# Which slots an expert's tokens take: list entries four slots apart in place of the first free ones

## The chip, the cores and the metric

One core of a Trainium2 chip runs the whole kernel in one launch. The metric is device time in microseconds (us). Three executions of the kernel before took 2247.76, 2249.0 and 2249.59 us, median 2249.0. The engines are TensorE (PE; PEld is its weight load), VectorE (DVE), ScalarE (ACT), GpSimd (POOL) and SyncE (SP). Data between HBM and the on-chip memory SBUF move on 16 DMA engines; SBUF has 128 partitions.

## The reference, cut to what matters

Two layers of a diffusion backbone: mixers of four kinds, then a mixture of experts. Only the mixture of experts is touched. A router picks 6 of 64 experts for each token; an expert is a gated network of width 256 on rows of 1024 float32 numbers (4096 bytes):

```python
hb = jax.nn.silu(xb @ w_gate[e]) * (xb @ w_up[e])
yb = (hb @ w_down[e]).astype(f32) * wb[:, None]
```

The results of a token's six experts are weighted and added. Layer 0 routes 512 tokens (256 latent, 256 context), layer 1 the 256 latent ones. The order of the tokens inside an expert does not matter to the result.

With the reference's inputs the router gives the 64 experts these numbers of tokens, sorted:

- layer 0: 120, 119, 111, 103, 99, 98, 93, 92, 91, 80, 79, 71, 69, 68, 67, 65, 62, 62, 62, 62, 51, 51, 51, 50, 49, 48, 48, 44, 44, 43, 43, 43, 42, 38, 37, 37, 37, 36, 35, 31, 30, 29, 29, 28, 28, 27, 27, 26, 26, 25, 25, 23, 22, 21, 20, 20, 20, 20, 17, 17, 16, 16, 15, 14 (3072 in all)
- layer 1: 68, 63, 57, 52, 49, 49, 47, 43, 43, 43, 42, 42, 41, 39, 38, 34, 33, 33, 31, 30, 29, 29, 28, 28, 26, 26, 25, 25, 24, 22, 22, 21, 21, 20, 20, 19, 18, 18, 18, 17, 17, 17, 16, 13, 13, 13, 11, 10, 9, 9, 8, 8, 7, 7, 6, 6, 6, 5, 5, 4, 4, 3, 3, 3 (1536 in all)

## The kernel before, in words

**Units.** The experts of a layer are ranked by their number of tokens. The FULL[l] largest (24 in layer 0, 8 in layer 1) are alone in a unit of 128 slots; the rest share units as pairs, 64 slots each, the larger half of them in slots 0 to 63 and the smaller half in 64 to 127 (moe_units, line 34). Layer 0 thus walks 44 units, layer 1 36: three pairs first, two pairs last, and the whole experts spread between the others. A slot is a partition of SBUF.

**The list.** On VectorE, VT holds for each expert (partition) and token (column) a code, or 0 where the token did not choose it. list_round (line 1920) takes the eight largest codes of each expert into LST (max, line 1924) and strikes them out of VT (match_replace, line 1926). Round r fills columns 8r to 8r + 7, so that column s of LST is the token of slot s. Sixteen rounds fill 128 columns: the first eight ahead of the walk, the others in its units 0 and 1. TensorE multiplies LST by a permutation, so that slots lie on partitions and units on columns (lines 1196 and 1197 for the pairs, line 1279 in unit 1 for the whole experts). VectorE turns that into CODI (where a result row goes) and TOKI (which token row comes in; codes_of, lines 1932 and 1934). An empty slot gets an index out of bounds, which moves no row.

**The walk.** For each unit GpSimd issues an indirect DMA that gathers token rows into xg (gather_rows, line 2507) and one that scatters result rows into y_rows in HBM (scatter_rows, line 2512), 128 indices each. TensorE turns the rows around, multiplies by gate and up (`up`, eight steps of 512 columns, a pair's two experts in two strips), turns the result, and multiplies by down; VectorE and ScalarE copy between. The matmul helper records all of this under line 795, the transpose helper under 798.

**The loads.** SyncE loads each expert's three matrices, 1024 KB each (load_unit, lines 584 and 590), in five weight slots taken in turn; a load waits until TensorE has used up the slot's former expert. TensorE's `up` waits for gate and up of its unit, `down` for down. Rows and weights move on the same 16 DMA engines. VectorE's and ScalarE's copies and GpSimd's issues follow TensorE in each unit. What decides the order around the change is this walk, written out by hand; nothing is planned at run time except which expert stands in which unit.

Of the kernel before, what the change touches and what calls it, by code (L numbers as in the profile page):

```python
# [26 lines left out]
CAP = P  # L27
HALF = CAP // 2
# [102 lines left out]
class Steps:  # L131
# [17 lines left out]
    def done(self, engine, step, layer, *at, by=1):  # L149
        name = self.name(engine, step, layer)  # L150
        self.count[name] = self.count.get(name, 0) + by
        key = (engine, step, layer, *at)
        assert key not in self.seen, key
        self.seen[key] = self.count[name]
        return self.sem(name), by
# [31 lines left out]
def build(nc, io, out, known):  # L187

    with ExitStack() as ctx:
        st = Steps(nc, ctx, known)  # L190
        done, after = st.done, st.after
# [23 lines left out]
        bank = [ctx.enter_context(nc.psum_tensor(f'bank{b}', [P, 512], F32)) for b in range(8)]  # L215
# [28 lines left out]
        DZ, at = area(0, NT, 272)  # L244
        GP, at_gdn = area(at, 6, 520)
        x_rows, _ = area(at_gdn, NT, D)
        AV, at = area(at_gdn, NT, 128)
        BV, at = area(at, NT, 256)
# [10 lines left out]
        QAT, at = area(at_qa, 2, T)  # L259
        KAT, at = area(at, T)  # L260
        RW, _ = area(at + T, 2, 768)
        RWH, _ = area(at + T, 4, 384)
        DQT, at = area(at, 2, T)
# [3 lines left out]
        DKT, at = area(at, 2, T)  # L267
        CV, _ = area(at, 6, T)
        PX = [PX3[:, q] for q in range(3)] + [area(at + 512, 512)[0]] + [ring[:, 2 * SLOT + 2048 + 512 * q:2 * SLOT + 2560 + 512 * q] for q in range(4)]
        CQT, at = area(at, 2, T, parts=96)  # L270
        CKT, at = area(at, T)
        KV, at = area(at, NT, 512)
        at_kf = at
        KF, at = area(at_kf, NT * 4, 96)
        PXT, _ = area(at_kf, 4, 512)
        SM, at = area(at, 512)
        NEGM, at = area(at, NT, 16)
        SUMS, at = area(at, NT, 16)
        RINV, at = area(at, NT, 16)
        ESINK, at = area(at, NT, 4)  # L280
        SST, at = area(at, NT, 4)
# [3 lines left out]
        at = at_gdn + 6 * T  # L285
        GQ, at = area(at, NT, 512, parts=64)
        GK, at = area(at, NT, 512, parts=64)
        at_w = at + 8 * NT * 8
        GA, at = area(ARENA - 256, NT, 8)
        GG, at = area(at, NT, 8)  # L290
        GB, at = area(at, NT, 8)
        GC, at = area(at, NT, 8)
        GN, at = area(at, NT, 8)
        GW, _ = area(at, NT * 8)
        GD, at = area(at, NT, 8)
        EG, at = area(at, NT, 8)
        EKD, at = area(at, NT, 8)
# [19 lines left out]
        WK, at = area(0, NT, 6)  # L317
        WS, at = area(at, NT)
        VT, at = (arena[0:NE, at:at + T], at + T)
        LST, at = (arena[0:NE, at:at + T], at + T)  # L320
        LEFT, at = area(at, 1)
        COLS = NE * (T // CAP + 1)
        KEYS, at = area(at, NE, parts=NE)
        PERM, at = area(at, NE, parts=NE)
        RANKC, at = area(at, 8, parts=NE)
        MASK, at = area(at, NT, NE)
        EID, at = area(at, NE, parts=1, dt=I32)
        CODI, at = (arena[:, at:at + COLS].bitcast(I32), at + COLS)
        TOKI, at = (arena[:, at:at + COLS].bitcast(I32), at + COLS)
        cix, at = (arena[:, at:at + 3].bitcast(I32), at + 3)  # L330
        tix, at = (arena[:, at:at + 3].bitcast(I32), at + 3)
        at_sh = at
        HR, _ = area(at_sh, NT, D)
        xg, at = area(at, 3, D)
        SH1, _ = area(at + 2 * T, 2, T)
        SH2, _ = area(at + 4 * T, 2, T)
        xgT, at = area(at, 2, D)
        sg, at = area(at, 2, FF)
        hh, at = area(at, 2, FF)
        hhT, at = area(at, 2, FF)  # L340
        extra_at, fifth_at = ARENA - SLOT, ARENA - 2 * SLOT
        assert at <= fifth_at, (at, fifth_at)
        rstd2_s, at = area(fifth_at, T)
        rstd2_t, at = area(at, T)
        LG, at = area(at, NT, 64)
        CH, at = area(at, NT, 64)
        TOP8, at = area(at, NT * 8, 8)
        GSC, at = area(at, NT, 8)
        GT8, at = area(at, NT, 8)
        GIX, at = area(at, NT, 8, dt=I32)  # L350
        GIF, at = area(at, NT, 8)
        GMK, at = area(at, NT, 8)
        OHG, at = area(at, NT * 4, 8)
        E8, at = area(at, NT, 8)
        EIX, at = area(at, NT, 8, dt=I32)
        EIF, at = area(at, NT, 8)
        OH, at = area(at, NT * 6, 64)
        OH2, at = area(at, NT * 6, 64)
        VC, at = area(at, NT, 64)
        SCORES, at = area(at, T)  # L360
        SHIFT, at = area(at, 2)
# [4 lines left out]
        rows_at, at = area(at_sh, 12, D)  # L366
# [105 lines left out]
        def more_starts(l):  # L472

            n = P * tiles(l)
            return [min(q, n - CAP) for q in range(HALF, n, CAP)]

        def in_slot(l, r):

# [314 lines left out]
        def _(pe):  # L793
            def mm(o, a, b, first=True, last=True):
                return pe.matmul(o, a, b, start=first, stop=last)  # L795
# [62 lines left out]
            for c in range(KD):  # L858
                if c == 7:
                    wait('DVE', 'start.cols', 0, 0)  # L860
                for i in range(NT):
                    last = tr(bank[(c + 1) % 8][:, P * i:P * i + P], x_rows[:, i, P * c:P * c + P])
                last.then_inc(*done('PE', 'start.x', 0, c))

            for l in range(DEPTH):
                n_tok = P * tiles(l)
# [30 lines left out]
                for u in range(UNITS):  # L897
                    if u >= 4:
                        wait(evac_engine(u), 'proj.out', l, u - 4)
                    if u < 6:  # L900
# [4 lines left out]
                        for k in range(KD):  # L905
                            if u == 0:
                                wait('ACT', 'norm1.bias', l, k)
                            last = mm(bank[u % 4][:, 0:n], w[:, k, P * u:P * u + P], hT[:, k, 0:n], k == 0, k == KD - 1)
                        last.then_inc(*done('PE', 'proj.dqkv', l, u))
                    else:  # L910
# [6 lines left out]
                        for x, y in piece_spans(l, pi, i):  # L917
                            for k in range(KD):
                                last = mm(bank[u % 4][:, x:y], hT[:, k, P * i:P * i + P], w[:, k, a + x:a + y], k == 0, k == KD - 1)
# [13 lines left out]
                for k, (src, _, r, _) in enumerate(TR):  # L933
# [19 lines left out]
                    for i in range(NT):  # L953
                        last = tr(bank[(k + 4) % 8][0:r, P * i:P * i + P], src(i))
# [5 lines left out]
                for v in range(8):  # L960
# [5 lines left out]
                    if v < 4:  # L966
                        for q in range(2):
                            last = mm(o[:, 0:384], CQT[:, q, P * i:P * i + P], w[0:96, 384 * q:384 * q + 384], q == 0, q == 1)
                    else:
                        if v == 4:  # L970
                            wait('DVE', 'tr.out', l, 9)
                        last = mm(o[:], CKT[:, P * i:P * i + P], w[:, 768:1280])
                    last.then_inc(*done('PE', 'up.unit', l, v))
                for k, (src, _, r, _) in enumerate(TM):
# [9 lines left out]
                    for i in range(NT):  # L984
                        last = tr(bank[(6 + k) % 8][0:r, P * i:P * i + P], src(i))
# [6 lines left out]
                for step in range(pairs + 3):  # L992
                    for u in (2 * step, 2 * step + 1):
                        if u < 2 * pairs:
                            q, k, _ = attention_map(*unit(u))
# [3 lines left out]
                    for u in turned(step - 2):  # L999
                        if 0 <= u < 2 * pairs:  # L1000
# [7 lines left out]
                            for n in range(len(key_tiles(u // 16))):  # L1008
                                last = tr(bank[4 + t % 2][:, P * n:P * n + P], PX[u % 8][:, P * n:P * n + P])
                            last.then_inc(*done('PE', 'att.pt', l, t))  # L1010
                    for u in turned(step - 3):
                        if 0 <= u < 2 * pairs:
# [7 lines left out]
                            for n, kt in enumerate(kts):  # L1020
                                last = mm(o, PXT[:, t % 4, P * n:P * n + P], attention_map(i, m)[2](kt), n == 0, n == len(kts) - 1)
# [9 lines left out]
                for c in range(2):  # L1031
                    a = slice(64 * c, 64 * c + 64)
                    last = mm(bank[4 * c][:, 32:64].rearrange("p (i n) -> p i n", n=8), ones[a, :], GG[a, :, :])
                last.then_inc(*done('PE', 'gc.unit', l))
                wait('Pool', 'kf.norm', l)
                for n in range(8):
# [3 lines left out]
                    for h in range(4):  # L1040
                        last = tr(bank[turn_bank(n)][0:64, P * h:P * h + P], GT[:, i, 256 * half + 64 * h:256 * half + 64 * h + 64])
                    last.then_inc(*done('PE', 'gq.unit', l, n))

                for s, name in PE_SCAN:
# [5 lines left out]
                    for d in range(2):  # L1050
# [10 lines left out]
                        for h in range(4):  # L1061
                            for c in range(2):
                                a, b = slice(64 * c, 64 * c + 64), slice(64 * h, 64 * h + 64)
                                tok = slice(P * h + 64 * c, P * h + 64 * c + 64)
                                q, k = GQ[:, i, tok], GK[:, i, tok]
                                if name == 'rb':
                                    if h == 0:
                                        last = mm(o[a, 0:256], ones[a, 0:64], w['cum'][a])
                                elif name in ('bt', 'attt', 'qgt'):
                                    last = mm(o[a, b], w[{'bt': 'b', 'attt': 'att', 'qgt': 'qg'}[name]][a, b], C('own')[a])  # L1070
                                elif name == 'u':
                                    last = mm(o[a, b], w['imt'][a, b], w['x2'][a, P * h:P * h + 64])
                                elif name == 'wt':
                                    last = mm(o[a, b], w['x2'][a, P * h + 64:P * h + P], w['imt'][a, b])
                                elif name in ('ws0', 'ws1'):
                                    n = int(name[-1])
                                    if c == half_of(n, d):
                                        last = mm(o[a, b], w['wt'][a, b], state(w, 2 * s + n)[a, b])
                                elif name == 'o':
# [3 lines left out]
                                    last = mm(o[a, b], w['attt'][a, b], w['vnew'][a, b], s == 0 and n == 0, True)  # L1083
                                elif name in ('sn0', 'sn1'):
                                    n = half_of(int(name[-1]), d)
                                    t = slice(64 * n, 64 * n + 64)
                                    last = mm(o[a, b], w['kdec'][t, b], w['vnew'][t, b])
                                elif name in ('x0', 'x2'):
                                    x, y = {'x0': ('z', 'r'), 'x2': ('m2t', 'x0')}[name]
                                    last = mm(o[a, P * h:P * h + P], w[x][a, b], w[y][a, P * h:P * h + P])  # L1090
                                else:
# [5 lines left out]
                                    last = mm(o[a, b], x, y)  # L1097
# [6 lines left out]
                for c in range(KD):  # L1104
                    if c >= 4:
                        wait(evac_engine(c), 'yt.out', l, c - 4)
                    for i in range(tiles(l)):
                        last = tr(bank[c % 4][:, P * i:P * i + P], Y[:, i, P * c:P * c + P])
# [3 lines left out]
                for m in range(KD):  # L1112
# [4 lines left out]
                    for k in range(KD):  # L1117
                        last = mm(bank[4 + m % 4][:, 0:n_tok], w[:, k, P * (m % 4):P * (m % 4) + P], YT[:, k, 0:n_tok], k == 0, k == KD - 1)
# [7 lines left out]
                for k in range(KD):  # L1126
                    wait('ACT', 'norm2.amp', l, k)
                    strip = slice(64 * (k % 2), 64 * (k % 2) + 64)
                    last = mm(bank[4][strip, 0:n_tok], w[:, k, :], hT[:, k, 0:n_tok], k < 2, k >= KD - 2)
# [144 lines left out]
                for u in range(1, n_units + 1):  # L1274
                    if u < n_units:
                        up(u, u % 2, units[u], first_load[u])
                    if u == 1:
                        wait('DVE', 'rt.list', l, CAP // 8 - 1)
                        mm(bank[7][:, 0:full], LST[:, 0:CAP], PERM[:, 0:full]).then_inc(*done('PE', 'rt.rest', l))
                    if u + 1 < n_units:  # L1280
                        gather_turn(u + 1, (u + 1) % RING, (u + 1) % 2, 16 * ((u + 1) // RING) + 16)
                    down(u - 1, (u - 1) % 2, units[u - 1], first_load[u - 1])
                    if u < n_units:
                        inner_turn(u, u % 2)
# [63 lines left out]
        def _(dve):  # L1348
# [57 lines left out]
            for l in range(DEPTH):  # L1406
# [513 lines left out]
                def list_round(r):  # L1920

                    if r > 0:
                        wait('DVE', 'rt.drop', l, r - 1)
                    dve.max(LST[:, 8 * r:8 * r + 8], VT[:, 0:n_tok]).then_inc(*done('DVE', 'rt.list', l, r))
                    wait('DVE', 'rt.list', l, r)
                    dve.match_replace(VT[:, 0:n_tok], LST[:, 8 * r:8 * r + 8], VT[:, 0:n_tok], 0.0).then_inc(*done('DVE', 'rt.drop', l, r))

                full, n_pairs = FULL[l], (NE - FULL[l]) // 2

# [642 lines left out]
```

## Time and profile before

| | us |
|---|---|
| median of three runs | 2249.0 |
| profiled execution, span from first to last instruction | 2259.9 |
| TensorE busy in it | 2068.0 |
| VectorE busy | 680.9 |
| ScalarE busy | 501.6 |
| GpSimd busy | 277.3 |

The profiled execution's own time is its span; what lies around the span is not recorded. It is 10.9 us above the median of the runs. DMA moved 558.58 MB. The granted clock of TensorE averages 0.964 of full speed. In the profile, L795 is line 795 of the kernel; `bank<-ring,arena` means that the tile bank is written from tiles ring and arena; SPq is SyncE's queue, where loads are issued. The expert walk of layer 0 lies about between 654 and 1212 us, that of layer 1 between 1660 and 2212 us.

### The profile page before, as it was taken

The numbers are of one execution on the slowest core, as the hardware profiler recorded it, in microseconds if no ns is written. First come the engines' busy times: TensorE is split into PE (matmuls) and PEld (weight loads), VectorE is DVE, ScalarE is ACT, GpSimd is POOL, SyncE is SP. The second block draws the span as 40 slices with busy tenths as digits, with TensorE's granted clock in tenths as the row PEclk, the third lists the DMA queues.
The fourth block names the chain that finished last, engine by engine and source line by source line (L and its number), as shares of the span: only waits on it lengthen the run. The fifth ranks groups of instructions, "written<-read, shape, count | busy, mean of one in ns | idle before, by whom it ended". The sixth has DMA issues, their size and how long they took to land.

```text
span 2259.9 us, 34268 instructions
## 1 busy us (share of the span) xinstructions
PE 2068.0 (92%) x14092; PEld 1166.2 (52%) x14092; DVE 680.9 (30%) x1548; ACT 501.6 (22%) x1141; POOL 277.3 (12%) x323
## 2 busy tenths in 40 slices
PE   6999999999998999999998998999997888888888
PEld 3445567984443443444444666689763333333334
DVE  2022267652651111111112442666261111111113
ACT  2101265332301111111111212634221111111111
POOL 0030000310111111111110000022011111111110
PEclk9999999999999999999999999999999999999999
DMA  9586410001199999999995411100169999999973
GB/s 392 190 234 235 159 38 1 4 4 61 52 385 425 422 414 390 403 375 366 400 381 244 187 37 38 38 2 4 62 285 401 419 386 390 405 401 398 397 327 134
DMA packets 136122, 558.58 MB, mean 247 GB/s; under 512 B 27424, under 2 KB 60925, under 8 KB 85917
## 3 DMA queue, kind: packets, MB, share of 16 engines
q1 hardware_dynamic: 109757, 494.74, 54.4%
q0 software_dynamic: 24192, 38.54, 4.9%
q10 hardware_dynamic: 2016, 23.07, 2.5%
q8 instruction: 115, 1.88, 0.3%
q14 instruction: 42, 0.34, 0.0%
HBM read 556.26 MB, written 46.14 MB: 267 GB/s over the span
## 4 chain that ended last, share of the span: by engine, by line
PE 60%; DMA 27%; DVE 5%; SPq 2%; ACT 2%; issue 2%; ACTq 0%; DVEq 0%; POOLq 0%
PE bank L795 56%; DMA ring<-in_moe_w_up 16%; DMA arena<-in_moe_w_up 8%; PE bank L798 4%; DMA ring<-in_w_ada 1%; DMA ring<-y_rows 1%; SPq L584 1%; DVE arena L1358 1%; ACT arena L2053 1%; DMA arena<-y_rows 1%; DVE h_t L1358 1%; ACT L2053 1%; SPq L572 1%; DVE h_t L1361 0%; DVE ring L1358 0%
## 5 line engine op out<-in xcount | busy, mean ns | idle before, releaser
L795 PE MATMUL bank<-ring,arena 128*64 128x512 f32 (+4 forms) x2688 | 715.5, 520 | 72.9 <-DMA ring<-in_moe_w_up 55.0
L795 PE MATMUL bank<-arena 64*64 64x64 f32 (+6 forms) x5676 | 699.3, 322 | 50.8 <-DMA ring<-in_moe_w_up 20.0
L795 PEld LDWEIGHTS bank<-arena 64*64 64x64 f32 (+3 forms) x5676 | 354.6, 147 | 262.1 <-issue 238.3
L795 PEld LDWEIGHTS bank<-ring,arena 128*64 128x64 f32 (+3 forms) x2688 | 269.8, 151 | 346.5 <-issue 334.5
L2050 ACT ACTIVATE arena<-bank 128x256 f32<-128x256 f32 (+6 forms) x478 | 215.1, 461 | 561.5 <-PE bank L795 387.4
L1358 DVE TENSOR_TENSOR arena<-arena,bank 128x256 f32<-128x256 f32 (+2 forms) x112 | 47.7, 426 | 714.7 <-ACT arena L2053 692.9
L798 PEld LDWEIGHTS bank<-cst,arena 128*128 128x128 f32 (+2 forms) x1214 | 156.8, 176 | 133.3 <-issue 113.0
L795 PE MATMUL bank<-ring,h_t 128*128 128x384 f32 (+5 forms) x704 | 192.4, 430 | 0.0
L798 PE MATMUL bank<-cst,arena 128*128 128x128 f32 (+2 forms) x1214 | 184.4, 288 | 8.3 <-ACT arena L2050 4.2
L2512 POOL DMA_INDIRECT y_rows<-h_t,arena x80 | 80.1, 1002 | 882.8 <-DVE h_t L1976 882.8
L2053 ACT ACTIVATE arena<-bank 128x256 f32<-128x256 f32 (+1 forms) x86 | 33.4, 388 | 686.5 <-PE bank L795 686.5
L795 PEld LDWEIGHTS bank<-ring,h_t 128*128 128x128 f32 x704 | 117.9, 192 | 61.1 <-issue 1.9
L795 PE MATMUL bank<-h_t,ring 128*128 128x512 f32 (+4 forms) x416 | 136.2, 490 | 0.8 <-ACT h_t L2053 0.8
L1976 DVE COPY h_t<-bank 128x512 f32<-128x512 f32 x80 | 55.3, 692 | 228.0 <-PE bank L795 228.0
L795 PE MATMUL bank<-arena,ring 64*64 64x64 f32 (+2 forms) x576 | 114.9, 370 | 1.9 <-ACT arena L2050 1.4
L2050 ACT ACTIVATE h_t<-bank 128x512 f32<-128x512 f32 (+1 forms) x86 | 50.1, 582 | 241.8 <-PE bank L795 241.8
L795 PEld LDWEIGHTS bank<-h_t,ring 128*128 128x128 f32 (+1 forms) x416 | 70.8, 187 | 58.8 <-issue 54.3
L795 PE MATMUL bank<-cst 128*128 128x512 f32 x204 | 97.5, 628 | 0.0
L2507 POOL DMA_INDIRECT arena<-h_rows,arena x80 | 81.7, 1022 | 110.3 <-DVE arena L1934 58.7
L795 PEld LDWEIGHTS bank<-arena,ring 128*128 128x128 f32 (+1 forms) x576 | 69.9, 167 | 44.4 <-issue 37.1
L1475 DVE COPY arena<-bank 128x128 f32<-128x128 f32 (+5 forms) x38 | 11.2, 335 | 190.6 <-PE bank L795 190.6
L795 PEld LDWEIGHTS bank<-cst 128*128 128x128 f32 x204 | 39.2, 199 | 45.1 <-issue 44.8
(192 smaller groups left out, 1350.4 us busy)
## 6 DMA issues: line engine op xcount, KB each, us to landing
ring<-in_moe_w_gate SPq DMA_DIRECT2D x78, 1024.0 KB, 14.7
ring<-in_moe_w_up SPq DMA_DIRECT2D x78, 1024.0 KB, 23.4
ring<-in_moe_w_down SPq DMA_DIRECT2D x78, 1024.0 KB, 20.0
arena<-in_moe_w_gate SPq DMA_DIRECT2D x50, 1024.0 KB, 15.2
arena<-in_moe_w_up SPq DMA_DIRECT2D x50, 1024.0 KB, 23.3
arena<-in_moe_w_down SPq DMA_DIRECT2D x50, 1024.0 KB, 18.4
ring<-in_w_ada SPq DMA_DIRECT2D x52, 576.0 KB, 5.1
ring<-in_w_in SPq DMA_DIRECT2D x12, 1152.0 KB, 11.3
```

The source lines that it names most:

```text
L572: e = sp.value_load(EID[0:1, r:r + 1], min_val=0, max_val=NE - 1)
L584: sp.dma_start(gu[:, g], at_e[m][g].rearrange("(p k) n -> p k n", k=KD)).then_inc(st.sem(f'gu{n % SLOTS}_loaded'), 16)
L795: return pe.matmul(o, a, b, start=first, stop=last)
L798: return pe.transpose(o, a, ident[0:a.shape[0], 0:a.shape[0]])
L1358: return dve.tensor_tensor(o, a, b, op)
L1475: last = dve.tensor_copy(*piece_views(dst, to, bank[u % 4], at_, n, i))
L1976: dve.tensor_copy(yy[:, r, 0:512], bank[4][:]).then_inc(m_sem(l, 'yy_dve'), 1)
L2050: return act.activation(dst, src, ACT.Copy, scale=factor)
L2053: return act.activation(o, a, f, **kw)
L2507: pool.indirect_dma_start(xg[:, u % RING, :], None, h2_rows, bass.IndirectOffsetOnAxis(ap=TOKI[:, q:q + 1], axis=0), bounds_check=last_tok ...
L2512: pool.indirect_dma_start(y_rows, bass.IndirectOffsetOnAxis(ap=CODI[:, q:q + 1], axis=0), yy[:, u % RING, :], None, bounds_check=last_code ...
```

## The change

A round's eight entries no longer go to eight neighbouring columns of LST but to eight columns four apart: round r starts at column HALF * (r // 8) + 32 * (r % 2) + (r % 8) // 2. Rounds 0 and 1 take columns 0, 4, ... 28 and 32, 36, ... 60, rounds 2 and 3 columns 1, 5, ... and 33, 37, ..., and so on; after eight rounds columns 0 to 63 are full, as before. For whole experts the 128 columns are put on partitions in four blocks of 32, the second and third block exchanged: columns 0 to 31 on partitions 0 to 31, columns 64 to 95 on 32 to 63, columns 32 to 63 on 64 to 95, and columns 96 to 127 on 96 to 127. Pairs keep their two multiplications.

```diff
+        def list_slots(r):
+
+            at = HALF * (r // 8) + 32 * (r % 2) + r % 8 // 2
+            return LST[:, at:at + 29:4]
...
                     if u == 1:
                         wait('DVE', 'rt.list', l, CAP // 8 - 1)
-                        mm(bank[7][:, 0:full], LST[:, 0:CAP], PERM[:, 0:full]).then_inc(*done('PE', 'rt.rest', l))
+                        for h, q in ((0, 0), (0, 1), (1, 0), (1, 1)):
+                            at, to = HALF * q + 32 * h, HALF * h + 32 * q
+                            last = mm(bank[7][to:to + 32, 0:full], LST[:, at:at + 32], PERM[:, 0:full])
+                        last.then_inc(*done('PE', 'rt.rest', l))
...
-                    dve.max(LST[:, 8 * r:8 * r + 8], VT[:, 0:n_tok]).then_inc(*done('DVE', 'rt.list', l, r))
+                    dve.max(list_slots(r), VT[:, 0:n_tok]).then_inc(*done('DVE', 'rt.list', l, r))
                     wait('DVE', 'rt.list', l, r)
-                    dve.match_replace(VT[:, 0:n_tok], LST[:, 8 * r:8 * r + 8], VT[:, 0:n_tok], 0.0).then_inc(*done('DVE', 'rt.drop', l, r))
+                    dve.match_replace(VT[:, 0:n_tok], list_slots(r), VT[:, 0:n_tok], 0.0).then_inc(*done('DVE', 'rt.drop', l, r))
```

HALF is 64, CAP 128, `full` is FULL[l].

## Rows read from the trace of the kernel before

**Rows 1.** The page: the span, and GB/s in 40 slices of it.
```profile
span 2259.9 us, 34268 instructions
...
GB/s 392 190 234 235 159 38 1 4 4 61 52 385 425 422 414 390 403 375 366 400 381 244 187 37 38 38 2 4 62 285 401 419 386 390 405 401 398 397 327 134
```

**Rows 2.** The page: the chain that ended last, by line.
```profile
PE bank L795 56%; DMA ring<-in_moe_w_up 16%; DMA arena<-in_moe_w_up 8%; PE bank L798 4%; DMA ring<-in_w_ada 1%; DMA ring<-y_rows 1%; SPq L584 1%; DVE arena L1358 1%; ACT arena L2053 1%; DMA arena<-y_rows 1%; DVE h_t L1358 1%; ACT L2053 1%; 
```

**Rows 3.** Stretches: us; busy PE, PEld, DVE, ACT, POOL; clock, DMA share, GB/s.
```profile
654.00:845.00 191.00, 178.84 (x680) 78.66 (x680) 32.09 (x59) 27.01 (x60) 29.43 (x29) 0.96 1.01 418
845.00:1206.00 361.00, 341.14 (x1232) 151.51 (x1230) 50.40 (x84) 51.76 (x112) 54.75 (x54) 0.97 0.91 370
1654.00:1780.00 126.00, 106.23 (x464) 51.61 (x464) 34.33 (x97) 12.49 (x27) 15.67 (x16) 0.93 0.96 395
1780.00:2206.00 426.00, 370.72 (x1512) 154.01 (x1510) 52.36 (x87) 54.04 (x117) 56.45 (x56) 0.94 0.94 386
```

**Rows 4.** DMA queues, layer 0's walk (660 to 1212): packets, MB, share of 16 engines.
```profile
GB/s 383 422 425 426 425 424 423 424 415 424 408 426 401 424 405 366 425 332 412 417 381 420 299 415 385 403 393 335 414 313 417 404 357 424 339 418 359 407 191 20
...
q1 hardware_dynamic: 25655, 186.72, 82.0%
q0 software_dynamic: 12096, 24.09, 11.2%
```

**Rows 5.** DMA queues, layer 1's walk (1660 to 2212).
```profile
GB/s 419 425 427 404 425 351 413 414 423 426 384 310 420 421 426 296 412 425 421 357 417 420 426 371 380 423 426 414 331 420 426 422 316 422 422 425 420 423 193 9
...
q1 hardware_dynamic: 27618, 201.09, 87.5%
q0 software_dynamic: 10224, 12.52, 6.2%
```

**Rows 6.** SyncE's queue in time order: the first expert load of each layer.
```profile
617.91 0.36 SPq L584 DMA_DIRECT2D arena<-in_moe_w_gate  x1
...
1657.80 0.37 SPq L584 DMA_DIRECT2D arena<-in_moe_w_gate  x1
```

**Rows 7.** The chain in time order (start, us): first up of layer 0, last up loads.
```profile
654.38 7.42 PE bank L795 x34
...
1171.49 24.01 DMA ring<-in_moe_w_up
...
2169.50 22.94 DMA ring<-in_moe_w_up
```

**Rows 8.** TensorE's waits in layer 0's walk: total us, times, longest.
```profile
PE bank L795 <- DMA ring<-in_moe_w_up: 24.7, 9, 6.8
PE bank L795 <- DMA arena<-in_moe_w_up: 7.0, 6, 3.3
```

**Rows 9.** TensorE's waits in layer 1's walk.
```profile
PE bank L795 <- DMA ring<-in_moe_w_up: 50.3, 17, 7.0
PE bank L795 <- DMA arena<-in_moe_w_up: 21.0, 9, 4.3
PE bank L795 <- DVE arena L1924: 2.2, 1, 2.2
```

**Rows 10.** TensorE in time order: an up after a stall, two unstalled, the last.
```profile
942.16 10.00 PE L795 MATMUL bank<-arena 128*64 128x512 f32 x32 [3.30 <-DMA arena<-in_moe_w_up]
...
956.75 7.03 PE L795 MATMUL bank<-ring,arena 128*128 128x512 f32 x16
...
968.52 7.03 PE L795 MATMUL bank<-ring,arena 128*128 128x512 f32 x16
...
1195.64 7.09 PE L795 MATMUL bank<-ring,arena 128*64 128x512 f32 x32 [3.70 <-DMA ring<-in_moe_w_up]
```

**Rows 11.** SyncE's queue waiting in layer 0's walk.
```profile
SPq L590 <- PE bank L795: 321.0, 40, 16.1
```

**Rows 12.** List: the code matmul of 128 columns, a pair's two, the value loads.
```profile
661.39 0.40 PE L795 MATMUL bank<-arena 64*128 64x24 f32 x2
...
1664.20 0.30 PE L795 MATMUL bank<-arena 64*64 64x28 f32 x4 [2.16 <-DVE arena L1924]
...
L1926 DVE MATCH_VALUE_LOAD arena<-arena x16: 83/83/83, 1657.4 to 1691.1; 64x8 f32 x16
```

## The prediction

> **What bounds the kernel now.** I read the page first: the span, the moved bytes in 40 slices and the chain that ended last. The bytes stand near 400 GB/s in two long stretches, the expert walks of the two layers, and the chain names the expert weights' up load (ring and arena) for 24% of the span and TensorE for 60% [rows 1, 2]. So the change, which touches only which slot a token takes in those walks, acts where DMA and TensorE take turns.
>
> Next the table by stretches. In layer 0 the first 191 us run at a DMA share of 1.01 and 418 GB/s, the last 361 us at 0.91 and 370; layer 1 runs at 0.96 and 0.94 [rows 3]. A share of 1.01 is thus what 16 full engines read. Lower means that some of the 16 are idle while, by the chain, TensorE waits for loads. Two things can do this: loads held back until a weight slot is free, or unequal engines, since a load has landed only when its last engine is done.
>
> The queues of each walk price what an engine does. Queue 0 (the gathers and scatters) moved 24.09 MB in 12096 packets in 11.2% of 16 engines x 552 us = 989 us in layer 0, and 12.52 MB in 10224 packets in 6.2% = 548 us in layer 1 [rows 4, 5]. With rows of 4096 B that is 5881 rows and 6215 small packets, and 3057 and 7167. Two equations, two unknowns: **a row keeps an engine 0.159 us, a small packet 0.0085 us**. An empty slot thus still makes a packet, a cheap one. Queue 1 moved 201.09 MB in 87.5% [rows 5], 26.0 GB/s per engine; the 192 weight loads of 1 MiB in a layer are 12.58 MB per engine, 484 us.
>
> Which engine serves which slot no row says, so I try three patterns against the time there was. The reference's routing (token counts in the section on the reference) puts, with slots filled from 0, so many rows in each slot; each is moved twice, gathered and scattered, by the same engine as I assume. If four neighbouring slots, and the four that lie 32 further on, share an engine, the fullest engine has 331 rows in layer 0 and the emptiest 25; in layer 1 208 and 0. Fullest: 484 + 2 x 331 x 0.159 = 589 us, and 484 + 66 + 1 (160 empty slots) = 551; divided by the 1.01, 583 and 546. Eight neighbouring slots per engine: 352 and 288 rows, 590 and 570 us. Slots dealt one by one, modulo 16: 221 and 131 rows, 548 and 521.
>
> The time there was: layer 0's loads start at 617.9 and the last up load lands at 1171.5 + 24.0 = 1195.5; two of 192 loads (5 us) follow: 583 us. Layer 1: 1657.8 to 2192.4 and 5 us, 540 us [rows 6, 7]. Blocks of four fit both within 1%; eights would need 30 us more than layer 1 had, and the round leaves 35 and 19 us unexplained. So I hold that **the fullest engine bounds both walks**.
>
> **The change, part by part.** Nothing is moved between queues and no instruction waits for anything new. (1) The list. Every round's eight entries go to eight slots four apart, the next round's to the other 32. In blocks of four, the eight entries of a round fall on eight engines. Experts with 128 slots get their four 32-blocks interleaved, so that their first 64 tokens lie half on the lower and half on the upper 64 partitions. Adding up again: the fullest engine falls to 234 rows in layer 0 (emptiest 151) and 150 in layer 1 (46). Pairs keep the larger expert below, so lower engines stay fuller.
>
> Layer 0: 97 rows fewer, each twice, at 0.159 - 0.0085: 29.2 us; layer 1: 58 rows, 17.5 us. By the 1.01: 28.9 and 17.3.
>
> What is late next? In layer 1, nothing: a unit costs TensorE 11.77 us (one up to the next, unstalled) [rows 10], 36 units 424 us, far under 540, and it waits 50.3 + 21.0 us for up loads [rows 9], so 16 to 17 of the 17.3 arrive; I take 16. In layer 0, TensorE: its first up is at 654.4, its last at 1195.6 [rows 7, 10], 541 us for 43 steps that need 43 x 11.77 = 506. Only 35 us can come back, in stalls (24.7 + 7.0 us [rows 8]) and in ups after a stall, which run 10.0 us instead of 7.1 [rows 10], while the granted clock of the two stretches averages 0.96 and 0.97, partly the lower of its levels, 1.2 of 2.4 GHz [rows 3]. The engines' new end, 583 - 29 = 554 us, puts the last up at 1167; TensorE's floor is 1160.5. With two limits 6 us apart and five weight slots between them neither runs at its floor: I take two thirds, 20 us; bounds 8 (the stalls of the late stretch stay) and 29.
>
> What a transfer can reach is the hinge. The pieces show slices of 426 GB/s in both walks, repeatedly [rows 4, 5], so equal engines can have it. The Trainium skill, page "DMA: Bandwidth & Descriptors", section "Where 436 GB/s comes from", says that for transfers between HBM and SBUF the HBM side, some 358 GB/s per core, binds. By that rule engines made equal would gain nothing and the sum would be 0; layer 1's walk, 201.09 + 12.52 MB, would by itself take 597 us, where the trace has 552 [rows 5]. The trace decides, and the sum is kept.
>
> (2) Four matmuls of 32 columns in place of one of 128, once a layer. Before, 0.40 us [rows 12]; the nearest narrow form is 0.30 us for two, so 0.6: plus 0.2 us. It stands in unit 1, ahead of a load wait of up to 6.8 us [rows 8] that hides it: 0. Uncovered 0.4 us for both layers. Behind it the second codes stay on VectorE, needed only from unit 3 on. (3) Strided writes and loads of eight entries. Value loads cost 0.08 us, 16 a layer [rows 12]; no row shows a stride. Below: 0, as eight entries can hardly get cheaper; above: the load doubled, 1.3 us per layer, of which only the first half lies ahead of the walk. I take 0, the number of entries being the same; layer 1's TensorE waits 2.2 us for the list's end [rows 9], so up to 0.7 us could show.
>
> Sum: 20 + 16 = **36 us**. The profiled span, 2259.9 us, is 10.9 above the median 2249.0 of the runs; nothing outside the span is known. 2259.9 becomes 2224, the median **2213 us**.
>
> **The rivals.** *Slots hold the loads.* The load queue waited 321 us in layer 0 for TensorE to free slots [rows 11], and single slices fall to 299 GB/s [rows 4]. If the loads come as late as their slots, layer 0 gives back nothing but its first stalls and layer 1 about two thirds: 5 + 12 = 17 us, 2232. Against it: TensorE frees slots late because it waits for loads itself, and the fullest engine's sum leaves no idle time. Chance 0.14.
>
> *A slow engine inherits the rows.* Engines that now carry few rows get more; the one with slots 28 to 31 of the lower half has 86 rows in layer 1 and gets 119, 31 under the new fullest. If it is slower on the weights by more than 31 x 2 x 0.15 / 484 = 1.9%, it ends last; before, that took 122 rows, 7.6%. At 5% it eats 15 us per layer: 2249 - 14 - 2 = 2233. The fit within 1% speaks neither way below 6%. The Trainium skill, same page, section "Latency and other measured facts", calls DMA engines 7 and 15 usually slower than the rest, without a size. No row here shows single engines. Chance 0.04.
>
> *Dealt one by one.* With slots modulo 16, entries four apart pile up: the first 16 of a list hit four engines, and the fullest goes from 221 to 307 and from 131 to 220 rows. Layer 1 then needs (484 + 70 + 1) / 1.01 = 550 us where it had 540; it decides from 193 rows on. If the 19 us it now loses elsewhere stay, it is 89 x 2 x 0.15 = 27 us: 2276; with layer 0's 26, 2302. Against it: the misfit above, 35 and 19 us. Chance 0.05, slower.
>
> *It does nothing*: something unseen in both walks, reads of HBM perhaps, sets 583 and 540. The fit would be chance twice. 0.05, at 2249.
>
> **How the numbers follow.** The forecast, gains of 24 to 46 us (8 + 16 to 29 + 17), 2203 to 2225, has 0.70; more than that 0.02. The range leaves out the two cases at and above 2249, gains over 48 us, and half of the slots' case beyond 2236: 2201 to 2236. A measurement tells apart about 0.2%, 4.5 us: faster 0.70 + 0.02 + 0.14 + 0.04 = 0.90, same 0.05, slower 0.05.
>
> **What would show it.** Right: in the late stretch of layer 0 and in layer 1 the share rises toward 0.97 with over 395 GB/s, median landing of up loads falls, queue 0 keeps its rows and small packets, TensorE's stalls in layer 0 halve, layer 1's walk shortens by about 16 us and layer 0's by 20. Wrong: layer 1 unchanged (the pattern is not the fours), layer 0 unchanged with layer 1 faster (slots or TensorE), a share falling below 0.9 with both longer (one by one), or a list phase longer by microseconds.

## The result, and the profile after

The change takes 2196.65 us (median of 4 runs, 2196.13 to 2200.43), the kernel before 2248.86 on the same occasion: ratio 0.9768, 95% interval 0.9756 to 0.9780, a gain of 52 us where 36 were forecast and 48 was the end of the range.

The page of the change: span, moved bytes in 40 slices, and the chain by line (the numbers of lines grow by 5 to 8).

```profile
span 2195.2 us, 34292 instructions
...
GB/s 391 185 277 230 163 39 1 4 4 62 38 361 419 424 424 423 421 413 415 417 400 264 159 35 39 39 3 4 63 266 409 424 416 411 413 406 414 420 343 138
...
PE bank L800 63%; DMA ring<-in_moe_w_up 15%; PE bank L803 5%; DMA arena<-in_moe_w_up 2%; DMA ring<-y_rows 1%; DVE arena L1366 1%; DVE h_t L1366 1%; ACT arena L2061 1%; ACT L2061 1%; DMA arena<-y_rows 1%; DMA ring<-in_w_ada 1%; SPq L589 1%; 
```

Against [rows 1, 2] the up loads fall from 24% of the chain to 17%, and the second half of layer 0's walk moves 400 to 421 GB/s where it moved 366 to 403.

The stretches, cut like [rows 3] (columns as there): layer 0's first 191 us and the rest, layer 1's first 126 us and the rest.

```profile
642.00:833.00 191.00, 180.67 (x692) 79.46 (x693) 32.41 (x59) 27.20 (x59) 29.42 (x29) 0.97 1.01 421
833.00:1163.00 330.00, 327.04 (x1226) 147.03 (x1224) 49.83 (x83) 51.32 (x111) 54.73 (x54) 1.00 0.98 403
1610.00:1736.00 126.00, 108.28 (x479) 51.62 (x478) 34.66 (x95) 13.37 (x29) 15.37 (x16) 0.95 0.98 402
1736.00:2142.00 406.00, 362.62 (x1496) 150.21 (x1494) 51.63 (x86) 53.17 (x115) 56.08 (x57) 0.95 0.97 402
```

Read the last three numbers of each. The first 191 us have hardly changed, and layer 1 goes from a DMA share of 0.94 to 0.97. Layer 0's late stretch rises from 0.91 to 0.98, TensorE is busy 327 of its 330 us, and its granted clock is 1.00 of full speed, 2.4 GHz throughout, where it was 0.97. The queues of layer 1 from its first load to its last scatter:

```profile
q1 hardware_dynamic: 27648, 201.34, 90.3%
q0 software_dynamic: 10224, 12.52, 6.5%
```

Queue 0 has the packets and bytes of [rows 5] to the digit: as many rows and as many empty slots as before; by the counts of the experiments below they stand on other engines. TensorE's waits in the two walks, first layer 0 (648 to 1170), then layer 1 (1613 to 2147), and SyncE's wait in layer 0:

```profile
PE bank L800 <- DMA ring<-in_moe_w_up: 9.9, 4, 5.9
PE bank L800 <- DMA arena<-in_moe_w_up: 3.2, 4, 1.7
...
PE bank L800 <- DMA ring<-in_moe_w_up: 41.5, 14, 5.2
PE bank L800 <- DMA arena<-in_moe_w_up: 15.7, 7, 4.0
...
SPq L595 <- PE bank L800: 324.7, 41, 14.4
```

In layer 0, 31.7 us of waits [rows 8] become 13.1; in layer 1, 71.3 [rows 9] become 57.2. The load queue waits for slots as long as before ([rows 11], 321.0).

**Where the time came from.** A walk's length is read from GpSimd's scatters, the first and the last of each layer (start, us). The kernel before:

```profile
667.92 1.02 POOL L2512 DMA_INDIRECT y_rows<-h_t,arena  x1 [2.25 <-DVE h_t L1976]
...
1212.17 0.97 POOL L2512 DMA_INDIRECT y_rows<-h_t,arena  x1 [3.65 <-DVE h_t L1976]
...
1701.87 1.00 POOL L2512 DMA_INDIRECT y_rows<-h_t,arena  x1 [2.27 <-DVE h_t L1976]
...
2210.80 0.98 POOL L2512 DMA_INDIRECT y_rows<-h_t,arena  x1 [3.64 <-DVE h_t L1976]
```

and the change:

```profile
655.53 1.02 POOL L2520 DMA_INDIRECT y_rows<-h_t,arena  x1 [2.25 <-DVE h_t L1984]
...
1169.18 0.98 POOL L2520 DMA_INDIRECT y_rows<-h_t,arena  x1 [3.65 <-DVE h_t L1984]
...
1657.21 1.00 POOL L2520 DMA_INDIRECT y_rows<-h_t,arena  x1 [2.26 <-DVE h_t L1984]
...
2146.27 0.98 POOL L2520 DMA_INDIRECT y_rows<-h_t,arena  x1 [3.64 <-DVE h_t L1984]
```

Layer 0's walk goes from 544.25 to 513.65 us, 30.6 less; layer 1's from 508.93 to 489.06, 19.9 less; the stretch between the walks from 489.70 to 488.03, 1.7 less. That is 52.1 us, and the medians differ by 52.2. The two spans differ by 12.6 us more, and 12.4 of that lie ahead of layer 0's first scatter (667.9 against 655.5), where the change has touched nothing: the profiled execution of before was that much slower there.

### The profile page after: what moved, and what is told of

Same layout as the page of the kernel before. It is cut to its first block, busy times and chain, and to the rows that moved or that the text cites. A ratio compares the mean times of both kernels' runs of the same rounds, so it can differ in the third digit from the quotient of the medians.

```text
span 2195.2 us, 34292 instructions
## 1 busy us (share of the span) xinstructions
PE 2041.1 (93%) x14104; PEld 1156.1 (53%) x14104; DVE 681.9 (31%) x1548; ACT 501.6 (23%) x1141; POOL 277.1 (13%) x323
## 4 chain that ended last, share of the span: by engine, by line
PE 68%; DMA 20%; DVE 6%; ACT 2%; issue 2%; SPq 2%; ACTq 0%; DVEq 0%; POOLq 0%
PE bank L800 63%; DMA ring<-in_moe_w_up 15%; PE bank L803 5%; DMA arena<-in_moe_w_up 2%; DMA ring<-y_rows 1%; DVE arena L1366 1%; DVE h_t L1366 1%; ACT arena L2061 1%; ACT L2061 1%; DMA arena<-y_rows 1%; DMA ring<-in_w_ada 1%; SPq L589 1%; DVE ring L1366 1%; DVE h_t L1369 1%; ACT arena L2058 0%
## 5 line engine op out<-in xcount | busy, mean ns | idle before, releaser
L800 PE MATMUL bank<-ring,arena 128*64 128x512 f32 (+4 forms) x2688 | 701.4, 511 | 51.1 <-DMA ring<-in_moe_w_up 38.2
L800 PE MATMUL bank<-arena 64*64 64x64 f32 (+6 forms) x5688 | 687.7, 319 | 39.9 <-DMA ring<-in_moe_w_up 13.2
L800 PEld LDWEIGHTS bank<-arena 64*64 64x64 f32 (+4 forms) x5688 | 351.0, 147 | 246.1 <-issue 222.3
L1369 DVE SCALAR_TENSOR_TENSOR x_t<-bank,mod,x_t 128x256 f32<-128x256 f32 (+1 forms) x96 | 34.4, 411 | 90.5 <-PE bank L800 90.5
```

The costliest lines, as they stand in the source:

```text
L1369: return dve.scalar_tensor_tensor(out=o, in0=a, scalar=s, in1=b, op0=op0, op1=op1)
```

## The experiments

"Rows" is the number of token rows on the fullest engine, with four neighbouring slots and the four 32 further on sharing an engine. Walks are first to last scatter in the profiled execution, in us; differences in the text are taken before rounding. Two profiles of one arrangement differ by up to 1.3 us in a walk. Each ratio is to the kernel before, run beside it on the same chip (its medians were 2248.9 us beside the change, then 2256.6, 2257.2 and 2258.9).

| run | rows, layer 0 / 1 | walk 0 | walk 1 | ratio, 95% interval |
|---|---|---|---|---|
| before | 331 / 208 | 544.3 | 508.9 | 1 |
| the change | 234 / 150 | 513.7 | 489.1 | 0.9768 (0.9756 to 0.9780) |
| the change again | 234 / 150 | 513.7 | 490.1 | 0.9769 (0.9753 to 0.9786) |
| list step alone | 293 / 176 | 532.9 | 497.2 | 0.9916 (0.9893 to 0.9939) |
| whole experts alone | 295 / 180 | 533.5 | 498.9 | 0.9896 (0.9876 to 0.9916) |
| crowded on purpose | 352 / 288 | 550.5 | 533.9 | 1.0154 (1.0132 to 1.0176) |
| pairs turned over | 214 / 115 | 509.5 | 479.0 | 0.9733 (0.9711 to 0.9755) |
| pairs turned over, again | 214 / 115 | 509.8 | 477.8 | 0.9723 (0.9711 to 0.9736) |
| layer 0 alone | 234 / 208 | 513.1 | 508.1 | 0.9850 (0.9824 to 0.9875) |

**The two halves of the change.** The list step alone:

```diff
-                        for h, q in ((0, 0), (0, 1), (1, 0), (1, 1)):
-                            at, to = HALF * q + 32 * h, HALF * h + 32 * q
-                            last = mm(bank[7][to:to + 32, 0:full], LST[:, at:at + 32], PERM[:, 0:full])
-                        last.then_inc(*done('PE', 'rt.rest', l))
+                        mm(bank[7][:, 0:full], LST[:, 0:CAP], PERM[:, 0:full]).then_inc(*done('PE', 'rt.rest', l))
```

> The step-of-four list is kept, but whole experts put their columns straight on partitions again (their first 64 tokens all on the lower 64). Fullest engine (slots in blocks of four): layer 0 has 293 rows where before had 331 and the change 234, layer 1 has 176 where before had 208 and the change 150. Rows times 2 x 0.1505 us: 11.4 + 9.6 = 21 us under the kernel before, so about 2228. If the engines serve eight neighbouring slots each, the fullest has 303 and 188 rows as with the whole change, and nothing is lost against it: about 2197. If TensorE takes part of layer 0, the gain is smaller than 21.

The exchange of blocks for whole experts alone, put into the kernel before:

```diff
-                        mm(bank[7][:, 0:full], LST[:, 0:CAP], PERM[:, 0:full]).then_inc(*done('PE', 'rt.rest', l))
+                        for h, q in ((0, 0), (0, 1), (1, 0), (1, 1)):
+                            at, to = HALF * q + 32 * h, HALF * h + 32 * q
+                            last = mm(bank[7][to:to + 32, 0:full], LST[:, at:at + 32], PERM[:, 0:full])
+                        last.then_inc(*done('PE', 'rt.rest', l))
```

> The opposite part alone: the list is filled from the first column up as before, and only the whole experts' second and third block of 32 columns are exchanged on their way to the partitions. Blocks of four: fullest engine 295 rows in layer 0 (36 fewer than before) and 180 in layer 1 (28 fewer): 10.8 + 8.4 = 19 us under before, about 2230. Eight neighbouring slots per engine: 352 and 288 rows as before, no change, 2249.

Measured: the step takes 11.3 us from walk 0 and 11.7 from walk 1 (expected 11.4 and 9.6), the exchange 10.7 and 10.1 (10.8 and 8.4). Each half has the price of its rows, in each layer, and together they bring more than their sum in layer 0 (30.6 against 22), because a fullest engine is a maximum: with one half alone another group of slots stays full. Engines of eight neighbouring slots are excluded, since by them the exchange would have brought nothing. So is a mere imbalance between the lower and the upper 64 slots: in layer 1 the list step alone leaves the lower half its 1258 rows, and the walk still loses 11.7 us.

**Crowding on purpose.** From the change, with whole experts straight as in the first diff:

```diff
-            at = HALF * (r // 8) + 32 * (r % 2) + r % 8 // 2
-            return LST[:, at:at + 29:4]
+            at = HALF * (r // 8) + 32 * (r % 2) + 8 * (r % 8 // 2)
+            return LST[:, at:at + 8]
```

> The list is filled on purpose so that it crowds engines: slots 0 to 7, then 32 to 39, then 8 to 15, and so on; whole experts straight. Blocks of four (0 to 3 with 32 to 35 on one engine): the fullest has 352 rows in layer 0 (21 more than before) and 288 in layer 1 (80 more): 6 + 24 = 30 us slower than before, about 2279, nearly all of it in layer 1. Eight neighbouring slots per engine: 352 and 288 rows before and here, no change, 2249. Slots modulo 16: 236 and 146 rows where before has 221 and 131, 9 us slower at most. If loads held by weight slots set the time and not the engines, no change.

The walks grow by 6.2 and 24.9 us. Layer 1's first and last scatter:

```profile
1704.02 1.00 POOL L2517 DMA_INDIRECT y_rows<-h_t,arena  x1 [2.26 <-DVE h_t L1981]
...
2237.89 0.97 POOL L2517 DMA_INDIRECT y_rows<-h_t,arena  x1 [3.65 <-DVE h_t L1981]
```

A chance fit of the kernel before is thereby out: a list order that only the blocks of four call bad is bad by the amount they give. The late stretch of layer 1 in it, and its queues, show how an engine that is too full looks in a profile:

```profile
1774.00:2230.00 456.00, 384.46 (x1530) 159.18 (x1531) 52.77 (x88) 54.14 (x118) 58.31 (x58) 0.93 0.89 369
```

```profile
GB/s 284 421 429 384 414 358 410 425 423 424 315 370 423 423 378 301 425 424 418 252 426 422 425 251 413 420 425 257 336 425 426 378 274 423 424 423 341 423 66 12
```

TensorE waits, yet the DMA share is only 0.89, and slices at 425 GB/s alternate with slices at 252. I read this so: most engines are through with the loads issued, a few are not, and the next loads wait for a slot that TensorE can't free; the dips that looked like slots holding the loads would then be the fullest engine's trace. No row shows single engines; what is shown is that the walk grows with the rows of the fullest one. The Trainium skill, page "DMA: Bandwidth & Descriptors", section "The descriptor swizzle", gives this pattern for a transfer over 128 partitions: engine = 8 times the partition's half plus the three bits above its lowest two. It speaks of plain transfers; these runs agree with its grouping for an indirect DMA's 128 indices (which engine has which number they don't show). Gather and scatter were not tried apart, but a row of the fullest engine costs 0.31 to 0.32 us (worked out below), near the two moves at 0.159 of the prediction and not one, so both seem to follow it.

**Pairs turned over.** Of the pairs every second one puts its larger expert into the upper 64 slots:

```diff
-    pairs = [(full + j, full + n + j) for j in range(n)]
+    pairs = [(full + j, full + n + j)[::1 - 2 * (j % 2)] for j in range(n)]
...
-    return moe_units(l)[u][0]
+    return min(moe_units(l)[u])
...
-                mm(bank[0][0:HALF, P:P + n_pairs], LST[:, 0:HALF], PERM[:, full:full + n_pairs])
-                mm(bank[0][HALF:P, P:P + n_pairs], LST[:, 0:HALF], PERM[:, full + n_pairs:NE])
+                for h in range(2):
+                    for j in range(2):
+                        at = full + n_pairs * (h ^ j) + j
+                        mm(bank[0][HALF * h:HALF * h + HALF, P + j:P + n_pairs:2], LST[:, 0:HALF], PERM[:, at:at + n_pairs - j:2])
```

> The change, and on top of it every second pair puts its larger expert in the upper 64 slots, so that the upper eight engines share the load. Fullest engine: layer 0 has 214 rows where the change has 234, layer 1 has 115 where it has 150. Fullest engine alone: 6.0 + 10.5 = 16.5 us under the change, about 2180. If layer 0 is now at TensorE's own pace, only layer 1 gains: 10.5 us, about 2186. If engines no longer bind in either layer: 2197.

> The change itself once more, beside the next run on one chip. If the fullest engine bounds both walks: ratio near 0.977 as first measured.

> Every second pair turned over, once more, now beside the change on one chip. Fullest engine, with TensorE taking the last third of layer 0's part: 4 + 10.5 = 14.5 us under the change, a ratio of 0.970 to before. If it is no better than the change: the two ratios' intervals overlap.

On one chip the change took 2202.1 us (2201.7 to 2212.6) and this version 2193.6 (2188.9 to 2197.4): 8.5 us better, and the intervals of the two ratios, 0.9753 to 0.9786 and 0.9711 to 0.9736, do not touch. It beats both kernels. The four scatters of its second profile, and layer 1's late stretch:

```profile
659.25 1.02 POOL L2522 DMA_INDIRECT y_rows<-h_t,arena  x1 [2.24 <-DVE h_t L1986]
...
1169.07 0.97 POOL L2522 DMA_INDIRECT y_rows<-h_t,arena  x1 [3.65 <-DVE h_t L1986]
...
1660.39 1.00 POOL L2522 DMA_INDIRECT y_rows<-h_t,arena  x1 [2.26 <-DVE h_t L1986]
...
2138.15 0.97 POOL L2522 DMA_INDIRECT y_rows<-h_t,arena  x1 [3.64 <-DVE h_t L1986]
```

```profile
1740.00:2134.00 394.00, 354.96 (x1480) 147.59 (x1478) 51.64 (x86) 53.19 (x115) 54.80 (x55) 0.97 0.99 412
```

Beside the change's second profile walk 1 falls by 12.3 us (10.5 expected) and walk 0 by 3.9, not by the 6.0 of its rows: here TensorE begins to take its part. The stretch between the walks was 3.2 us longer than in that profile, which I can't explain; over the profiles of all runs it varies from 485.4 to 491.3 us.

**TensorE as the second limit.** Matmuls whose result nobody reads, in every unit but the first, in the change and in the kernel before:

```diff
                     if u < n_units:
                         inner_turn(u, u % 2)
+                        stay_busy(6, 2)
```

> The change, with two matmuls of 512 columns more in every unit after the first (0.86 us each unit, results not used): 37 us more of TensorE in layer 0's walk and 30 in layer 1's. Theory: in layer 0 the change brought the engines' limit down to TensorE's own pace (43 units of 11.7 us are 503 us, its walk from first to last scatter is 514), so that 26 to 37 us of the 37 show; in layer 1 TensorE waits for loads and nearly nothing shows, 0 to 4 us. Sum: 2223 to 2238. Rival, loads still bound layer 0 too: under 10 us in all.

> The same two matmuls in every unit of the kernel before. Theory: the fullest engine bounds layer 0's walk (544 us from first to last scatter; TensorE with the addition needs 503 + 37 = 540), so the addition fills TensorE's stalls and shows far less than with the change: 5 to 18 us in layer 0, 0 to 4 in layer 1. Rival, layer 0 before was set by TensorE and the slots it frees: 26 to 37 us, as with the change.

Ratios 1.0054 (1.0033 to 1.0076) and 1.0127 (1.0112 to 1.0142), both beyond what was expected. The expectation's own size was wrong: a float32 matmul of 512 columns stands as two in the trace, so that 74 us were added to layer 0, not 37. Walk 0 then takes 573.7 us in the one and 573.5 in the other: TensorE's need is some 577 (503 + 74), both run at its pace, and the slots no longer matter, while walk 1 keeps the difference (491.5 and 508.7). With one matmul, the 0.86 us a unit that were meant:

> The runs with two added matmuls a unit showed 1.72 us of TensorE each, not 0.86 (a float32 matmul of 512 columns is two of 0.43), so that both kernels met TensorE's pace in layer 0. One matmul a unit is the 0.86 us meant: layer 0 needs 503 + 37 = 540 us of TensorE from first to last scatter, where the change has 514. Theory (layer 0 of the change stands at TensorE's pace within some 11 us): its walk grows by 26 to 32 us; layer 1's by 0 to 2. About 2226 to 2231 against 2197.

> The same in the kernel before, whose layer 0 takes 544 us where TensorE with the addition needs 540. Theory (the fullest engine's rows set 544): the walk grows by 3 to 12 us, as two limits 4 us apart add a little; layer 1's by 0. If the two limits simply take turns, the walk grows by nearly the whole 37.

Ratios 0.9886 (0.9860 to 0.9911) and 1.0013 (0.9998 to 1.0027). First and last scatter of layer 0, the change with it:

```profile
666.37 1.02 POOL L2521 DMA_INDIRECT y_rows<-h_t,arena  x1 [2.25 <-DVE h_t L1985]
...
1204.90 0.97 POOL L2521 DMA_INDIRECT y_rows<-h_t,arena  x1 [3.91 <-DVE h_t L1985]
```

and the kernel before with it, with its stretches and TensorE's waits there:

```profile
663.02 1.02 POOL L2513 DMA_INDIRECT y_rows<-h_t,arena  x1 [2.25 <-DVE h_t L1977]
...
1208.17 0.97 POOL L2513 DMA_INDIRECT y_rows<-h_t,arena  x1 [3.90 <-DVE h_t L1977]
```

```profile
655.00:846.00 191.00, 186.01 (x692) 81.00 (x689) 26.96 (x47) 26.95 (x58) 29.35 (x29) 0.98 1.00 416
846.00:1203.00 357.00, 352.45 (x1285) 155.88 (x1283) 50.54 (x84) 52.20 (x113) 54.61 (x54) 1.00 0.91 369
```

```profile
PE bank L795 <- DMA ring<-in_moe_w_up: 7.8, 5, 4.5
PE bank L795 <- DMA arena<-in_moe_w_up: 1.6, 1, 1.6
```

The change's walk grows by 24.9 us (26 to 32 expected), from 513.65 to 538.53; TensorE's need was put at 540, a little high, as this walk shows. The walk of before grows by 0.9 us (3 to 12 expected), from 544.25 to 545.15, although some 37 us of TensorE were added: they went into its stalls (31.7 us before, 9.4 now) and into a full clock (1.00 in the late stretch against 0.97). The runs' ratio allows 0 to 6 us, far from the 37 of two limits that take turns. Look at the DMA share, 0.91 and 369 GB/s, as in [rows 3]: nothing about the transfers has changed. So two limits about 6 us apart (544 and 538.5) cost 1 us in this trace, and the walk takes the larger of the two.

**Layer 0 alone.** Layer 1 keeps the straight list and straight blocks:

```diff
-        def list_slots(r):
+        def list_slots(l, r):
+
+            if l > 0:
+                return LST[:, 8 * r:8 * r + 8]
...
                             at, to = HALF * q + 32 * h, HALF * h + 32 * q
+                            if l > 0:
+                                to = at
```

> The change in layer 0 alone; layer 1 fills its slots from the first up and puts whole experts straight. If the two layers' gains are their own: layer 0 gives 30.9 us as in the trace of the change, layer 1 nothing, ratio about 0.986. Had layer 0 given the 20 us that were forecast, 0.991.

Walk 0 is 513.1 us, as with the whole change; walk 1 508.1, as before. 0.9850 of 2249 is 34 us (28 to 40), which includes the 30.9 expected (30.6 by the scatters of the change) and not the 20 of the forecast.

## Why the prediction missed its range

**What held.** The price of a row, the pattern of four, the fullest engine as the bound of both walks, and the counts of rows: with them all six arrangements of slots come out in order, layer by layer. In layer 1 the walk follows the rows from 115 to 288 along one line, (533.9 - 477.8) / 173 = 0.324 us per row of the fullest engine, in layer 0 from 234 to 352, (550.49 - 513.65) / 118 = 0.312. Direction and place were right, and the small parts were as small as forecast: the four narrow matmuls took 0.25 us where the one had 0.38 (both in layer 1, the first line is before), cheaper than the 0.6 I took them for; the strided value load takes 87 to 91 ns instead of 83 [rows 12], the list's maximum 554 in the median instead of 546:

```profile
1695.38 0.38 PE L795 MATMUL bank<-arena 64*128 64x8 f32 x2
...
1650.86 0.25 PE L800 MATMUL bank<-arena 64*32 64x8 f32 x8
```

```profile
L1932 DVE MAX8 arena<-arena x32: 410/554/694, 604.7 to 1645.8; 64x8 f32<-64x512 f32 x16, 64x8 f32<-64x256 f32 x16
...
L1934 DVE MATCH_VALUE_LOAD arena<-arena x32: 87/89/91, 605.4 to 1646.3; 64x8 f32 x32
```

**The step that failed** is layer 0's term: "With two limits 6 us apart and five weight slots between them neither runs at its floor: I take two thirds, 20 us". Nothing was taken off: 30.6 us arrived, the engines' whole 28.9 and a little more. The sentence assumed that limits so close wear each other down. The run with one added matmul in the kernel before shows 0.9 us of that in its trace; with the pairs turned over, where the rows put the engines' limit still nearer to TensorE's, walk 0 fell 2 us short of its rows. The change's own late stretch shows how the two share the walk. Three units without a stall (starts of their ups):

```profile
1117.54 7.03 PE L800 MATMUL bank<-ring,arena 128*128 128x512 f32 x16
...
1129.31 7.03 PE L800 MATMUL bank<-arena 128*128 128x512 f32 x16
...
1152.65 7.09 PE L800 MATMUL bank<-ring,arena 128*64 128x512 f32 x32
```

From the first to the last of these are three units in 35.1 us, 11.7 each, the 503 us that the experiments used for 43. The early stretch is bound by full engines (share 1.01, before and after), the late one by TensorE (busy 327 of 330 us); each limit rules its own part. The prediction had both numbers, an up at 1167 by the engines and 1160.5 by TensorE; the larger of them, with no discount, is the forecast it should have made for layer 0: 29. That this comes near 30.6 shows the size for this walk; that the larger limit is a rule for walks whose parts are bound differently is not shown. A reading beside it was too general, that ups after a stall run 10.0 us instead of 7.1: the fourth line of [rows 10] stands behind a wait of 3.70 us and took 7.09.

**The smaller miss** is layer 1's term, 16 where 19.9 came: 1.3 us were cut from 17.3 for no reason that a row gave, and the price per row was a little low, 0.30 (0.1505 twice, over 1.01) against the 0.324 of the line. The same line gives 18.8 for 58 rows. Layer 0 has 10.6 of the missing 16 us, layer 1 3.9, and 1.7 lie between the walks, within what profiles vary by. The range failed with the terms: its end of 48 was the sum of the two full terms and a little, and 0.02 was left for more, while neither the price per row nor the rounding had a margin of its own.

**The rivals.** Slots that hold the loads: no; the load queue's wait stayed at 325 us while 31 us went, and the crowded list, which by it changes nothing, cost 31 us in the walks. A slow engine: no sign; no row shows single engines, but with the pairs turned over layer 1's engines carry 80 to 115 rows, so by estimate one slower by more than 35 x 0.3 / 484 = 2.2% on its weights would have ended last, and the walk still lies on the line. Slots dealt one by one: no; the crowded list would have cost 9 us at most by it, and cost 35 (ratio 1.0154). Doing nothing: no. The Trainium skill, page "DMA: Bandwidth & Descriptors", section "Where 436 GB/s comes from", has the HBM side bind at some 358 GB/s. The trace differs, and the measurement decides: the late stretches of both walks move 403 and 402 GB/s, and with the pairs turned over layer 1's moves 412.

## What to carry to other kernels

In these walks an indirect DMA that gave work to only some of its slots slowed the full-width loads beside it, at 0.31 to 0.32 us per row of the fullest engine, though mean bandwidth still looked high. Where the profile shows a DMA share below 1 while a compute engine waits for loads, add up the work of each engine, not the mean, and lay partly filled slots so that every group of slots that shares an engine gets the same number of rows. And take the larger of two close limits as the forecast, without a discount, unless a row shows that they interfere; here interference cost 1 to 2 us in the traces.

## What was not expected of the hardware

An index out of bounds still makes a packet: in layer 0 84 gathers and scatters made 12096 packets, 144 each, for 5881 rows, and in layer 1 queue 0 had 10224, again a multiple of 144, for 3057 rows [rows 4, 5]. The prediction's two equations put a packet without a row at some 0.0085 us against 0.159 for a row of 4096 bytes. And a stall can cost TensorE twice, in the wait and in the up behind it: one behind a wait of 3.30 us took 10.0 us instead of 7.1, though another, behind 3.70 us, took 7.09 [rows 10]. With some 37 us of useless matmuls the kernel before had a granted clock of 1.00 in layer 0's late stretch, and its walk grew by 0.9 us.
